# Hybrid decoder layer: RG-LRU gates on array quarters, and a new order of fills, gate sums and norms

## The chip, the cores and the metric

The kernel runs on the 8 NeuronCores of one Trainium2 chip, one sequence of the batch on each, with no traffic between them. The metric is the device time in microseconds of the slowest core, the median of several runs.

## What is computed

x is (8, 2048, 1024), f32. Cut to what matters, for one sequence:

```python
shift, scale, gate = split(silu(c) @ w_ada + b_ada)
h = rms_norm(x, norm_pre) * (1 + scale) + shift
xa, ga, q, k, v, gb = split(h @ w_in)          # 512 columns each
xa = causal_depthwise_conv(xa, conv_w, conv_b) # width 4
r = sigmoid(blockdiag(xa, w_a) + b_a)          # 8 blocks of 64 x 64
i = sigmoid(blockdiag(xa, w_x) + b_x)
a = exp(-8 * r * softplus(-lam))
h_t = a_t * h_{t-1} + sqrt(1 - a_t**2) * (i * xa)_t
ya = rms_norm(h_t * silu(ga), norm_rec)
yb = dilated_attention(rotary(q), rotary(k), v)    # 8 heads of 64, patterns (128,1), (512,4), (2048,16)
yb = rms_norm(yb * silu(gb), norm_att)
out = x + gate * rms_norm(concat(ya, yb) @ w_out, norm_post)
```

## The kernel before

It is written in Bass: each engine has its own stream of instructions in program order, and every dependence is a counting semaphore (wait_ge). Five phases follow one another: the load of x and the adaLN sums (to about 55 us), 16 slots of projections and RG-LRU (to about 320 us), the attention with the rest of the RG-LRU in its first items, the output projection, the store. The change lies in the slots.

**A slot** s stands for the chunk of 512 tokens tc = s//4 and the block of 128 channels cj = s%4 of the RG-LRU. On TensorE it holds gates(s-1) (L518), the projections of xa and ga (in_proj, L481; 8 matmuls each), two fills, the transposes of before(s), the other fills, lru_ss in slots 6, 10 and 14, and the transposes of here(s). **A fill** (L492) is one more block of projection of 8 matmuls, taken from the list FILL (L42): q, v and k in blocks of 128 tokens, g (gb) in blocks of 128 channels by 512 tokens. Slots 0 to 7 have q, v, q, v; slot 8 has k 0 to 2; slots 9 to 12 have k, g, k, g, k; slots 13 to 15 the rest. The projections of all slots take turns in PSUM banks 2 to 5: turn (L446) waits until the projection four before has been read. q and k blocks are read by VectorE's rotary (L1038: two multiplications out of the bank, L1050 and L1052, and a sum, L1056), then transposed by TensorE (L511) and evicted by ScalarE (L787). here(s) are the q and k blocks among the slot's first two fills, before(s) those among the later fills of slot s-1.

**The gates** (L518): xa after the convolution is XC, 128 channels by 512 tokens, f32. Each of r and i is one f32 matmul with a 128x128 block-diagonal weight that holds two 64x64 blocks, into banks 0 and 1 (6 and 7 in slot 15). ScalarE reads them with two Tanh (lru_gates, L719), then lru_decay (L729, two Exp), lru_tanh (L738), lru_sqrt (L746, Ln and Exp); a switch between Tanh and Ln/Exp loads a table, twice a slot. ScalarE's order in slot s: lru_tanh(s-2), evictions of v and g of slot s-1, lru_gates(s-1), evac_xa(s), lru_square(s-3), silu_ga(s), evictions of the first two fills, evac_qk of before(s), lru_decay(s-1), lru_sqrt(s-2), evac_qk of here(s).

**VectorE's order** in slot s (L1079): lru_scan(s-3) (L1011, begins with L1016, which waits for lru_sqrt(s-3)), rotaries of before(s), lru_input(s-2) (L1002), conv(s) (L987), rotaries of here(s), then what is spread over the slots: gate_part (L1059), one of the eight multiply-adds over 128x1024 that sum the third part of w_ada, two in each of slots 6 to 9; x_norm (L913) of the next 512 tokens in slots 0, 2 and 4, which the x_transposes of slots 1, 3 and 5 need; lru_norm (L1031), four operations on 128x512, in slots 7, 11 and 15; gate_row (L1067) in GN_SLOT, 11, where TensorE's gate_sum (L541) also is.

**Weights.** v and k share one buffer (WA[0]), q and g the other (WA[1]). GpSimd issues the loads (L378): in its loop over the slots it waits at s = 7 for all 16 v fills (L414) and loads k, at s = 8 for the last q fill (L417) and loads g, each ahead of tail(s), a copy of three columns. SyncE's queue holds in order the eight gate-weight loads (L341, each from the third on after a gate_part), two rows (L344), the store of v to DRAM for its reordering (L347), and the loads of V2 (L350, after slot 15's ga projection) and V3 (L353).

Of the kernel before, what the change touches and what calls it, by code (L numbers as in the profile page):

```python
# [11 lines left out]
AF = mybir.ActivationFunctionType  # L12
# [29 lines left out]
FILL = [[("q", 2 * s), ("v", 2 * s), ("q", 2 * s + 1), ("v", 2 * s + 1)] for s in range(8)]  # L42
# [4 lines left out]
NS = 16  # L47
# [5 lines left out]
GN_SLOT = 11  # L53
# [5 lines left out]
def build_program():  # L59
# [15 lines left out]
    with contextlib.ExitStack() as st:  # L75
# [369 lines left out]
        def _(pe):  # L445
# [131 lines left out]
            def scores(i):  # L577
# [83 lines left out]
        def _(act):  # L661
# [57 lines left out]
            def lru_gates(s):  # L719
# [183 lines left out]
        def _(dve):  # L903
# [98 lines left out]
            def lru_input(s):  # L1002
# [5 lines left out]
                dve.wait_ge(sem("a_ri"), 2 * s + 2)  # L1008
# [70 lines left out]
            for s in range(NS + 1):  # L1079
# [140 lines left out]
```

## Time and profile before

| | us |
|---|---|
| median of 3 runs | 538.28 (536.48 to 538.51) |
| the profiled execution | 538.2 |
| its span, core 3, the slowest | 536.7 (cores: 527.0 to 536.7) |
| TensorE busy | 418.3 (78%) |
| VectorE busy | 349.8 (65%) |
| ScalarE busy | 337.1 (63%) |
| GpSimd busy | 97.8 (18%) |
| DMA, mean over the span | 102 GB/s |

The profile is of one execution on the slowest core. Busy time of TensorE is modelled, and matmuls overlap, so the step from one group's start to the next's says more than its busy time. The granted clock is the share of TensorE's full clock (2.4 GHz) that it was given; 0.5 is 1.2 GHz. A wait in brackets is the idle time ahead of an instruction and what ended it.

### The profile page before, as it was taken

What the parts mean: (1) busy time and instruction counts of PE and PEld (TensorE: products, weight loads), DVE (VectorE), ACT (ScalarE), POOL (GpSimd) and SP (SyncE); (2) the same over time, 40 slices, a digit from 0 to 9 for tenths busy, and PEclk for the clock granted to TensorE, in tenths of its full rate; (3) what the DMA queues carried; (4) which work ended last, traced back from release to release, by engine and by line L of the source; (5) the groups of instructions that cost most, each with busy time, mean ns of one, the idle gap of its engine ahead of it and who ended that gap; (6) DMA issues with size and microseconds to landing.
All of it is one profiled execution on the core that took longest, in us unless ns stands there. A gap on an engine that the chain in (4) does not pass through costs nothing.

```text
span 536.7 us, 11494 instructions; the slowest of 8 cores (527.0 to 536.7 us)
## 1 busy us (share of the span) xinstructions
PE 418.3 (78%) x4180; PEld 229.0 (43%) x4180; DVE 349.8 (65%) x491; ACT 337.1 (63%) x494; POOL 97.8 (18%) x92
## 2 busy tenths in 40 slices
PE   0025999699799859899998753699999999299993
PEld 0025344354344324344443322476777777034441
DVE  0577567576879968969877364577877786224432
ACT  3202389779688638676668867678888887133331
POOL 1030000000000100000000000124543345135675
PEclk9999999989899979899998895589999999689998
DMA  8999960410202482630000072550000001208996
GB/s 213 341 302 208 210 178 12 106 53 1 78 2 79 82 155 78 159 78 2 1 0 1 1 227 86 75 87 4 3 4 2 4 3 33 90 28 277 302 303 228
DMA packets 15640, 54.95 MB, mean 102 GB/s; under 512 B 1632, under 2 KB 3808, under 8 KB 13920
## 3 DMA queue, kind: packets, MB, share of 16 engines
q1 hardware_dynamic: 12816, 45.81, 27.3%
q0 software_dynamic: 2768, 8.39, 9.8%
q8 instruction: 35, 0.57, 0.4%
q14 instruction: 21, 0.17, 0.1%
HBM read 52.10 MB, written 10.49 MB: 117 GB/s over the span
## 4 chain that ended last, share of the span: by engine, by line
PE 45%; DVE 15%; ACT 15%; DMA 12%; issue 8%; POOL 1%; SPq 1%; DVEq 1%; POOLq 0%; ACTq 0%
PE ps L655 10%; DMA big<-x 10%; PE ps L620 10%; PE ps L508 8%; PE ps L590 7%; PE ps L489 4%; DVE big L1020 3%; DMA big<-w_att 2%; ACT L734 2%; PE ps L503 2%; PE ps L530 2%; DVE big L1050 2%; DVE big L916 2%; ACT big L734 2%; DVE big L1052 2%
## 5 line engine op out<-in xcount | busy, mean ns | idle before, releaser
L508 PE MATMUL ps<-big 128*128 128x512 bf16 x384 | 93.0, 393 | 16.6 <-DMA big<-w_att 8.5
L844 ACT ACTIVATE big<-ps 128x1024 bf16<-128x1024 f32 x76 | 75.3, 1018 | 12.3 <-PE ps L590 11.7
L1115 DVE TENSOR_TENSOR big<-big 128x1024 bf16<-128x1024 bf16 x76 | 67.3, 911 | 23.6 <-ACT big L844 22.6
L620 PE MATMUL ps<-big 128*64 128x32 bf16 (+2 forms) x1784 | 72.6, 243 | 2.3 <-ACT big L764 1.8
L489 PE MATMUL ps<-big 128*128 128x512 bf16 x256 | 62.7, 399 | 8.7 <-ACT big L689 4.3
L508 PEld LDWEIGHTS ps<-big 128*128 128x128 bf16 x384 | 37.4, 100 | 63.0 <-issue 25.5
L590 PE MATMUL ps<-big 64*128 64x32 bf16 (+1 forms) x984 | 51.5, 251 | 16.1 <-ACT big L844 8.1
L655 PE MATMUL ps<-big 128*128 128x512 bf16 x256 | 58.8, 392 | 5.8 <-DVE big L1136 4.5
L620 PEld LDWEIGHTS ps<-big 128*64 128x64 bf16 x1784 | 52.6, 124 | 14.1 <-issue 10.5
L590 PEld LDWEIGHTS ps<-big 64*128 64x128 bf16 x984 | 35.2, 136 | 32.9 <-issue 32.2
L410 POOL COPY big<-big 128x3 f32<-128x3 f32 x16 | 4.0, 247 | 247.1 <-DVE big L998 247.1
L489 PEld LDWEIGHTS ps<-big 128*128 128x128 bf16 x256 | 25.8, 102 | 48.2 <-issue 24.7
L441 POOL TENSOR_TENSOR big<-big 128x1024 f32<-128x1024 f32 x16 | 37.5, 2348 | 34.8 <-DVE big L1164 34.8
L897 ACT ACTIVATE big<-ps 128x1024 bf16<-128x1024 f32 x16 | 16.4, 1024 | 40.8 <-PE ps L655 40.8
L655 PEld LDWEIGHTS ps<-big 128*128 128x128 bf16 x256 | 24.8, 100 | 40.1 <-issue 14.5
L431 POOL TENSOR_TENSOR big<-big 128x512 f32<-128x512 f32 x16 | 27.4, 1711 | 71.4 <-DVE big L1126 71.4
L998 DVE SCALAR_TENSOR_TENSOR big<-big 128x512 f32<-128x512 f32 x48 | 36.1, 751 | 5.3
L530 PE MATMUL ps<-big 128*128 128x512 f32 x64 | 33.6, 650 | 4.9 <-ACT big L764 4.9
L465 PE MATMUL ps<-big 128*128 128x128 bf16 x128 | 11.0, 257 | 33.7 <-DVE big L916 33.6
L503 PE MATMUL ps<-big 128*128 128x512 bf16 x128 | 29.7, 379 | 0.0
L1160 DVE RECIPROCAL big<-big 128x1 f32<-128x1 f32 x16 | 2.6, 164 | 37.6 <-ACT big L899 37.6
L675 ACT ACTIVATE big<-big 128x1024 bf16<-128x1024 f32 x16 | 16.8, 1053 | 16.0 <-DMA big<-x 16.0
(112 smaller groups left out, 618.8 us busy)
## 6 DMA issues: line engine op xcount, KB each, us to landing
big<-x SPq DMA_DIRECT2D x32, 512.0 KB, 6.6
big<-w_ada SPq DMA_DIRECT2D x8, 1024.0 KB, 19.2
out<-big SPq DMA_DIRECT2D x16, 512.0 KB, 4.3
big<-w_att POOLq DMA_DIRECT2D x4, 1024.0 KB, 16.8
big<-w_ada SPq DMA_DIRECT2D x8, 512.0 KB, 5.0
big<-vscr SPq DMA_DIRECT2D x2, 2048.0 KB, 10.5
big<-w_lru POOLq DMA_DIRECT2D x8, 256.0 KB, 27.9
vscr<-big SPq DMA_DIRECT2D x1, 2048.0 KB, 13.3
```

The costliest lines, as they stand in the source:

```text
L431: pool.tensor_tensor(out=YB4[j], in0=TN, in1=sgb[:, j, ch * 512:(ch + 1) * 512], op=ALU.mult).then_inc(sem("p_yb"), 1)
L441: pool.tensor_tensor(out=T5[s], in0=T5[s], in1=xs5[s], op=ALU.add).then_inc(sem("p_add"), 1)
L489: ins = pe.matmul(o, lhsT=WX[g][:, cj, kc, :], rhs=hT[:, kc, tc * 512:(tc + 1) * 512], start=(kc == 0), stop=(kc == 7))
L503: ins = pe.matmul(o, lhsT=W_[:, kc, cj * 128:(cj + 1) * 128], rhs=hT[:, kc, tc * 512:(tc + 1) * 512], start=(kc == 0), stop=(kc == 7))
L508: ins = pe.matmul(o, lhsT=hT[:, kc, i * 128:(i + 1) * 128], rhs=W_[:, kc, :], start=(kc == 0), stop=(kc == 7))
L530: pe.matmul(bank(gate_bank(s, g)), lhsT=wbd[:, g * 4 + cj, :], rhs=XC[s % 2], start=True, stop=True).then_inc(sem("t_gate"), 1)
L590: ins = pe.matmul(bank(sb_ + a, lo, hi), lhsT=lh, rhs=rh, start=True, stop=True)
L620: ins = pe.matmul(of, lhsT=lh, rhs=rh, start=fresh[what, a], stop=False, skip_group_check=True)
L655: ins = pe.matmul(bank(b0 + h), lhsT=yT[:, ec, blk * 128:(blk + 1) * 128], rhs=woutb[:, ec, h * 512:(h + 1) * 512], start=(ec == 0), stop= ...
L844: act.activation(out=Pt[pt], in_=view(ps[:, sb_ * 512:sb_ * 512 + 1], [[512, 2], [1, 512]]), func=AF.Exp, scale=0.125).then_inc(sem("a_e"), 1)
L998: dve.scalar_tensor_tensor(out=C_, in0=X[:, 1 + k:513 + k], scalar=ppc(PP_CONVW + cj * 4 + k), in1=C_, op0=ALU.mult, op1=ALU.add).then_inc ...
L1115: dve.tensor_tensor(out=pv, in0=pv, in1=mview, op=ALU.mult).then_inc(sem("v_p"), 1)
```

## The change

- Gates on quarters: each of the two f32 matmuls becomes two with 64 rows and 64 columns. For r the quarters are the two on the diagonal, for i the other two, so that all four are disjoint. The halves of i come out swapped in their bank; ScalarE reads them back with two Tanh of 64 partitions each instead of one of 128. Its semaphore a_ri now counts three per slot, and the numbers that wait for it follow.
- FILL: slot 6 is v 12, q 12, v 13, v 14 and slot 7 is v 15, q 13, q 14, q 15. Before, they were q 12, v 12, q 13, v 13 and q 14, v 14, q 15, v 15.
- gate_part: two in slot 6, one in 7, none in 8, two in 9, two in 10, one in 11. gate_sum and gate_row go from slot 11 to 12. lru_norm(0) goes from slot 7 to 9, lru_norm(1) from 11 to 13.

```diff
-FILL = [[("q", 2 * s), ("v", 2 * s), ("q", 2 * s + 1), ("v", 2 * s + 1)] for s in range(8)]
+FILL = [[("q", 2 * s), ("v", 2 * s), ("q", 2 * s + 1), ("v", 2 * s + 1)] for s in range(6)]
+FILL += [[("v", 12), ("q", 12), ("v", 13), ("v", 14)], [("v", 15), ("q", 13), ("q", 14), ("q", 15)]]
...
-GN_SLOT = 11
+GN_SLOT = 12
+
+GATE_PART = {6: (0, 1), 7: (2,), 9: (3, 4), 10: (5, 6), 11: (7,)}
+NORM_SLOT = {9: 0, 13: 1, 15: 2}
...
@@ TensorE, gates(s)
-                        pe.wait_ge(sem("a_ri"), 2 * (s - 1) + g + 1)
+                        pe.wait_ge(sem("a_ri"), 3 * (s - 1) + 2 * g + 1)
                     if g == 0 and s >= 6 and (s - 6) % 4 == 0:
                         pe.wait_ge(sem("a_rbc"), 2 * ((s - 6) // 4) + 1)
-                    pe.matmul(bank(gate_bank(s, g)), lhsT=wbd[:, g * 4 + cj, :], rhs=XC[s % 2], start=True, stop=True).then_inc(sem("t_gate"), 1)
+
+                for g in range(2):
+                    for a in range(2):
+                        k0, m0 = 64 * a, 64 * (a ^ g)
+                        ins = pe.matmul(bank(gate_bank(s, g), 0, 512, m0, m0 + 64), lhsT=wbd[k0:k0 + 64, g * 4 + cj, m0:m0 + 64], rhs=XC[s % 2][k0:k0 + 64, :],
+                                        start=True, stop=True)
+                    ins.then_inc(sem("t_gate"), 1)
...
@@ ScalarE, lru_gates(s)
-                act.activation(out=II[s % 2], in_=bank(gate_bank(s, 1)), func=AF.Tanh, scale=0.5, bias=smc(SM_HB + 4 + cj)).then_inc(sem("a_ri"), 1)
+                for a in range(2):
+                    p0, q0 = 64 * a, 64 * (1 - a)
+                    act.activation(out=II[s % 2][p0:p0 + 64, :], in_=bank(gate_bank(s, 1), 0, 512, q0, q0 + 64), func=AF.Tanh, scale=0.5,
+                                   bias=sm[q0:q0 + 64, SM_HB + 4 + cj:SM_HB + 5 + cj]).then_inc(sem("a_ri"), 1)
...
@@ VectorE, the loop over slots
-                if 6 <= s < 10:
-                    gate_part(2 * (s - 6))
-                    gate_part(2 * (s - 6) + 1)
+                for kc in GATE_PART.get(s, ()):
+                    gate_part(kc)
                 if s in XN_SLOT:
                     x_norm(XN_SLOT[s])
-                if s >= 7 and (s - 7) % 4 == 0:
-                    lru_norm((s - 7) // 4)
+                if s in NORM_SLOT:
+                    lru_norm(NORM_SLOT[s])
...
@@ kernel(), on the host
-            wbd[0:64, g, cj, 0:64] = w[2 * cj]
-            wbd[64:128, g, cj, 64:128] = w[2 * cj + 1]
+            for a in range(2):
+                m0 = 64 * (a ^ g)
+                wbd[64 * a:64 * a + 64, g, cj, m0:m0 + 64] = w[2 * cj + a]
...
-    pp_shared[:, PP_BX:PP_BX + 4] = col(b_rg_x[0], 4)
+    pp_shared[:, PP_BX:PP_BX + 4] = np.roll(col(b_rg_x[0], 4), 64, axis=0)
```

## Rows read from the trace of the kernel before

**Rows 1.** TensorE's waits, 60 to 320 us: us in total, times, longest.

```profile
PE ps L508 <- DMA big<-w_att: 8.5, 1, 8.5
...
PE ps L508 <- DVE big L1052: 8.1, 5, 3.0
...
PE ps L530 <- ACT big L764: 4.9, 3, 3.0
...
PE ps L465 <- DVE big L916: 2.9, 3, 1.1
```

**Rows 2.** Timeline of TensorE, slots 6 to 8: start, us, instructions, [wait, releaser].

```profile
167.53 1.96 PE L530 MATMUL ps<-big 128*128 128x512 f32 x4 [1.21 <-ACT big L764]
...
176.45 3.62 PE L508 MATMUL ps<-big 128*128 128x512 bf16 x16
...
180.13 1.94 PE L530 MATMUL ps<-big 128*128 128x512 f32 x4
...
194.06 5.00 PE L508 MATMUL ps<-big 128*128 128x512 bf16 x16 [8.54 <-DMA big<-w_att]
```

**Rows 3.** Timeline of GpSimd, the issue of k's weights.

```profile
180.62 0.53 POOL L378 DMA_DIRECT2D big<-w_att  x1 [16.93 <-PE ps L508]
```

**Rows 4.** Windows: length, busy of each engine, granted clock, DMA share, GB/s.

```profile
85.00:97.00 12.00, 12.00 (x60) 5.66 (x59) 6.27 (x10) 11.33 (x19) 0.18 (x1) 1.00 0.00 0
...
176.00:182.00 6.00, 6.00 (x31) 2.93 (x30) 5.62 (x8) 5.38 (x8) 1.38 (x3) 1.00 0.03 4
...
182.00:194.00 12.00, 3.52 (x17) 1.38 (x15) 10.92 (x17) 5.57 (x9) 0.40 (x1) 0.84 0.97 183
```

**Rows 5.** Timeline of VectorE: the start of slots 7 to 13.

```profile
167.41 0.68 DVE L1016 TENSOR_TENSOR big<-big 128x512 f32<-128x512 f32 x1
...
184.45 0.68 DVE L1016 TENSOR_TENSOR big<-big 128x512 f32<-128x512 f32 x1
...
204.77 0.69 DVE L1016 TENSOR_TENSOR big<-big 128x512 f32<-128x512 f32 x1
...
219.15 0.68 DVE L1016 TENSOR_TENSOR big<-big 128x512 f32<-128x512 f32 x1
...
236.84 0.69 DVE L1016 TENSOR_TENSOR big<-big 128x512 f32<-128x512 f32 x1 [3.55 <-ACT big L751]
...
255.95 0.68 DVE L1016 TENSOR_TENSOR big<-big 128x512 f32<-128x512 f32 x1
...
271.67 0.69 DVE L1016 TENSOR_TENSOR big<-big 128x512 f32<-128x512 f32 x1 [1.58 <-ACT big L751]
```

**Rows 6.** Timeline of TensorE: second projection of slots 10 and 12.

```profile
223.54 2.96 PE L489 MATMUL ps<-big 128*128 128x512 bf16 x8 [2.00 <-DVE big L1052]
...
260.33 1.89 PE L489 MATMUL ps<-big 128*128 128x512 bf16 x8 [1.29 <-DVE big L1052]
```

**Rows 7.** Groups by form: line, tile, count | busy us, mean ns | idle before.

```profile
L1065 DVE SCALAR_TENSOR_TENSOR big<-big 128x1024 f32<-128x1024 f32 x7 | 9.0, 1282 | 0.4
...
L1035 DVE SCALAR_TENSOR_TENSOR big<-big 128x512 bf16<-128x512 bf16 x16 | 10.9, 745 | 0.0
```

**Rows 8.** Groups by form: the gates, on TensorE and ScalarE.

```profile
L530 PE MATMUL ps<-big 128*128 128x512 f32 x64 | 33.6, 650 | 4.9 <-ACT big L764 4.9
...
L726 ACT ACTIVATE big<-ps,big 128x512 f32<-128x512 f32 x16 | 10.9, 682 | 0.0
```

**Rows 9.** Timeline of TensorE in the attention: L590 scores, L620 values.

```profile
405.59 0.63 PE L620 MATMUL ps<-big 128*64 128x128 bf16 x10
...
409.51 0.40 PE L590 MATMUL ps<-big 64*128 64x128 bf16 x8
...
409.84 1.06 PE L620 MATMUL ps<-big 128*64 128x128 bf16 x16
```

**Rows 10.** ScalarE's waits, 60 to 320 us.

```profile
ACT big L785 <- PE ps L503: 17.9, 9, 3.7
```

**Rows 11.** Timeline of ScalarE: the attention's first exp.

```profile
325.23 1.02 ACT L844 ACTIVATE big<-ps 128x1024 bf16<-128x1024 f32 x1
```

More of the change, by code:

```diff
@@ L525, in gates @@
                     elif s >= 1:
-                        pe.wait_ge(sem("a_ri"), 2 * (s - 1) + g + 1)
+                        pe.wait_ge(sem("a_ri"), 3 * (s - 1) + 2 * g + 1)
                     if g == 0 and s >= 6 and (s - 6) % 4 == 0:
                         pe.wait_ge(sem("a_rbc"), 2 * ((s - 6) // 4) + 1)
-                    pe.matmul(bank(gate_bank(s, g)), lhsT=wbd[:, g * 4 + cj, :], rhs=XC[s % 2], start=True, stop=True).then_inc(sem("t_gate"), 1)
+                for g in range(2):
[4 more added lines that the diff above has]
+                    ins.then_inc(sem("t_gate"), 1)
             def lru_ss(tc, b):
                 pe.wait_ge(sem("a_sq"), 4 * tc + 4)
-                pe.wait_ge(sem("a_ri"), 2 * (4 * tc + 5) + 1 if b == 0 else 2 * NS)
+                pe.wait_ge(sem("a_ri"), 3 * (4 * tc + 5) + 1 if b == 0 else 3 * NS)
                 for cj in range(4):
@@ L582, in scores @@
                 elif i == 0:
-                    pe.wait_ge(sem("a_ri"), 2 * (NS - 1))
+                    pe.wait_ge(sem("a_ri"), 3 * (NS - 1))
                 else:
@@ L725, in lru_gates @@
                 act.wait_ge(sem("t_gate"), 2 * s + 2)
-                act.activation(out=II[s % 2], in_=bank(gate_bank(s, 1)), func=AF.Tanh, scale=0.5, bias=smc(SM_HB + 4 + cj)).then_inc(sem("a_ri"), 1)
+                for a in range(2):
+                    p0, q0 = 64 * a, 64 * (1 - a)
+                    act.activation(out=II[s % 2][p0:p0 + 64, :], in_=bank(gate_bank(s, 1), 0, 512, q0, q0 + 64), func=AF.Tanh, scale=0.5,
+                                   bias=sm[q0:q0 + 64, SM_HB + 4 + cj:SM_HB + 5 + cj]).then_inc(sem("a_ri"), 1)
             def lru_decay(s):
                 cj = s % 4
-                act.wait_ge(sem("a_ri"), 2 * s + 1)
+                act.wait_ge(sem("a_ri"), 3 * s + 1)
                 if s >= 2:
@@ L739, in lru_tanh @@
                 cj = s % 4
-                act.wait_ge(sem("a_ri"), 2 * s + 1)
+                act.wait_ge(sem("a_ri"), 3 * s + 1)
                 if s < NS - 1:
@@ L1007, in lru_input @@
                 dve.wait_ge(sem("v_a2"), s + 1)
-                dve.wait_ge(sem("a_ri"), 2 * s + 2)
+                dve.wait_ge(sem("a_ri"), 3 * s + 3)
                 dve.scalar_tensor_tensor(out=TT, in0=II[s % 2], scalar=1.0, in1=XC[s % 2], op0=ALU.add, op1=ALU.mult).then_inc(sem("v_u"), 1)
```

## The prediction, made before the changed kernel ran

> **What bounds the kernel now.** I read the share of busy time first (the table above: no engine is full), then TensorE's waits between 60 and 320 us, where all of the edit lies [rows 1]. The reader is to see that they are few: one wait of 8.5 us for a weight load, 8.1 us in five waits for L1052, VectorE's second read of a projection bank in rotary(), 4.9 us for the Ln of lru_rstd (L764), and 2.9 us in three for x_norm (L916). The timeline of TensorE around the first shows its place: slot 8 starts with gates(7) at 180.13, and k 0 starts only at 194.06, 8.54 us after the input projections were done, at the low clock (5.00 us for 16 matmuls, where q 15 and v 15 with one transpose behind them take 3.68 from 176.45 to 180.13, so 1.73 a fill) [rows 2]. GpSimd issues k's load at 180.62, as it waited for v 15, the last fill of slot 7 [rows 3]; g's load is next in its queue and has nothing to wait for by then. The load of k is thus 13.4 us under way. The windows say why it is so long: next to nothing moves until 182 (4 GB/s), then 183 GB/s at a DMA share of 0.97 until 194, for gate weights and g's load besides k's [rows 4].
>
> From slot 8 on the order of time is set by a loop. VectorE starts slot s at t(s) with the scan, then the rotaries of before(s); the second input projection waits for the first of these (it takes that bank), then come fills, transposes, ScalarE's evictions, decay and sqrt, and the sqrt releases VectorE's next slot. The starts t(7) to t(13) are 167.41, 184.45, 204.77, 219.15, 236.84, 255.95, 271.67 [rows 5]. Slot lengths: 17.0, 20.3, 14.4, 17.7, 19.1, 15.7 us. The brackets tell which are VectorE's own work (no wait ahead of t(8), t(9), t(10), t(12)) and which the loop's (t(11) and t(13) wait for the sqrt). So the loop takes 15.7 us at full clock and 17.7 in slot 10, where a wait of 2.00 us was followed by slow matmuls (2.96 us for 8, against 1.89 after a wait of 1.29) [rows 6].
>
> **VectorE's work, slot by slot.** One gate part is 1.28 us, one of lru_norm's four operations 0.745, less 0.06 of overlap each, so a norm is 2.7 [rows 7]. Slot 9 was unstalled: 14.4 us with two rotaries and two gate parts. Slot 11: 19.1 with three rotaries, a norm and the gate row (I take 2.6 for its four operations, from what is left). So three rotaries make 13.8, two 11.8, one rotary 2.06, the rest of a slot 7.7. With the new order: slot 7 has one rotary and one gate part, 11.0 (was 17.0). Slot 8 has four rotaries (q 14, q 15, k 0, k 1) and no gate part, 15.9 (was 16.4 of work and 3.9 of waits, 20.3). Slot 9 gets a norm, 11.8+2.6+2.7 = 17.1 (was 14.4). Slot 10: 13.8+2.6 = 16.4. Slot 11: 15.1, below the loop, so 15.7. Slot 12: gate row, 16.4. Slot 13: norm, 16.6, of which only the last 2.7 are new and lie behind all that TensorE waits for. The work is not less: 6 us of it leave slot 7 for slots 8 to 13. What pays is that slots 7 and 8 were late.
>
> **The gates.** Before, a gates() is two matmuls of f32, each of which the trace shows as two passes, 64 in all, 650 ns each with its tail [rows 8]; four of them occupy 1.77 us from 180.13 to the input projections, 0.43 us a pass [rows 2]. Now there are four matmuls on quarters, eight passes of 512 columns. No row shows f32 on quarters. The nearest are bf16. Eight matmuls of 64 rows and 128 columns take 0.40 us with their tail, ten on 64 output columns (eight of 128 and two of 512) 0.63 us, where one after another, at the 216 ns that 512 columns take in a fill, they would need 0.43 and 0.86 [rows 2, 9]. So row halves overlap, and column halves too. Sixteen of the latter need 1.06 us for as many columns as the ten, as each has its own weights: eight f32 weight loads a slot can bind as well. Of the 0.40 us, 0.22 is streaming in four pairs; from the 0.18 left I take 0.12 for a change of tiling, two per gates(). Bounds for gates(): all four quarters at once, 2x0.43+0.24 = 1.1 us, a gain of 0.67; nothing at once, 8x0.43+0.24 = 3.7, a loss of 1.9. Between them stands a staircase: if matmuls start in program order and the second pass of a quarter waits for its first, only the second pass of one and the first of the next overlap, five steps of 0.43 and 0.24: 2.4 us, a loss of 0.6. I take 1.1, as both kinds of halves overlap in the attention, and keep 2.4 as the main rival. The Trainium skill, "TensorE: Matmul & The Clock Gate", Part 3: Packing small matmuls — row/col tiling, says that different tiles run at once but that matmuls start and end strictly in program order; by that rule the staircase is what one gets from two-pass f32, and the sum would be 532 and not 529. No row here has two passes of one quarter in a row.
>
> Waits: both of gates()'s waits for ScalarE now stand ahead of all four matmuls; those readers belong to the slot before and are long done, so nothing.
>
> **ScalarE** does II in two halves of 64 partitions. A 128x512 activation there is 682 ns [rows 8], about 0.57 from start to start once the overlap with the next is taken off. A half has the same 512 columns: I take +0.57 a slot (bounds 0.3 if partitions counted, 0.7), 9 us in all. From slot 9 on it lies ahead of evictions of g for which ScalarE waits on TensorE, 17.9 us in nine waits [rows 10], so nothing. In slots 1 to 6 ScalarE is full with the squares of x (11.33 of 12.00 us from 85 to 97) [rows 4], and its chain ends in x_norm, for which TensorE waits 2.9 us in three transposes [rows 1]. There the extra 0.57 falls on the path five times (gates 0 to 4), 2.9 us, less the little that ScalarE still waits there (0.67 of 12 us): I take half, +1.5 us by slot 6 (bounds 0.5 and 2.9). The gain of the gates in slots 1 and 3 to 6 goes into waits for x_norm, rotary and L764 that are there already; only slots 2 and 7 keep it.
>
> **The k weights.** gates(6) starts at 167.53+1.5 = 169.0; then 1.1, the projections 3.45, v 15 1.73: it ends at 175.3 instead of 179.9. The load is issued 0.75 later, 176.0. TensorE needs it after three q fills (5.2), a transpose (0.2), gates (1.1) and projections (3.45): 185.3. How long it takes is bounded by 13.4 from above [rows 3] and, for 1 MB alone at 183 GB/s with the 1.4 us before the first bytes, 7.1 from below [rows 4]. It now has the queue to itself for 5 us, as g's load waits for q 15 and one gate-weight load comes at 180; I take 9.3: it lands at 185.3. The 8.5 us wait goes, the slow matmuls behind it too. The cover is thin: each us over 9.3 is a us of waiting.
>
> **What is late next** is VectorE: t(7) = 167.41+1.5 = 168.9, +0.5 for an eviction that it now catches up with, +11.0: t(8) = 180.4. +15.9: t(9) = 196.3 (was 204.77; the loop over k 1's transposes and the sqrt ends at about 194.5). +17.1: t(10) = 213.4 (was 219.15). Here TensorE's slot is five fills, two projections, three transposes and the gates, 8.6+3.5+0.7+1.1 = 13.9 us, so that it idles some 3 us per slot, in one piece ahead of the second projection, and a slow clock behind it makes the loop 17.7: I take 17.0 for slot 10 and slot 12, halfway between 16.4 and 17.6. t(11) = 230.4, t(12) = 246.1, t(13) = 263.1 instead of 271.67: 8.6 us earlier. In slots 14 and 15 TensorE leads ScalarE to g 14, so the gates give 0.67 twice; in the hand-over to the attention ScalarE alone is the chain, from gates(15) to the first exp at 325.23 [rows 11], and the second half costs 0.57. Gain 0.8. On SyncE's queue the store of v stands behind the gate weights and now leaves with slot 11's gate part, at about 246; V2's load, which must follow it, waits for slot 15's gate projection anyway, at about 290, so the 40 us between cover it. On GpSimd's queue tail(7) now stands behind a shorter wait, tail(8) behind one for q 15 that ends sooner than its own. Attention and tail: no change.
> Sum: 8.6+0.8 = 9.4; 538.2-9.4 = 528.8, rounded 529. The profiled execution's 538.2 is the median's 538.3; its span, 536.7, lies 1.5 below, and that offset I leave.
>
> **Rivals.**
> 1. Staircase, gates 2.4 us: v 15 0.5 to 1 later, slots 14 and 15 lose 1.3 instead of gaining 1.3, but slots 10 and 12 have a shorter idle piece: 532. For it: passes come in pairs. Against: halves overlap.
> 2. The k load still takes 13.4 us: it lands at 189.4, 4.1 late; k 1's transposes, evictions and the sqrt push t(9) to 200: 533. For it: both loads are on one queue. Against: g is 5 us behind now.
> 3. The clock falls in every slot from 10 to 12: 3x17.7 instead of 49.7, and some in slot 9: 533 to 534. The wait moves from the DMA to a slow TensorE.
> 4. Slower: quarters don't overlap in f32, gates take 3.7 us. Then slots 2 and 7 bear 1.9 each and slots 1, 4 and 6 half of it once their waits are used up (6.7), slots 14 and 15 another 3.9 and gates(15) 1.9; with 8.6 of gain at t(13) left, less some of the 6.7: 541. It decides from about 3 us per gates().
> 5. The waits in slots 1 to 6 swallow ScalarE's half and slots 10 and 12 stay at full clock: 526.
>
> **Chances.** Forecast 0.42; staircase 0.26; late load 0.10; clock 0.10; slower 0.06; the more favourable case 0.06. A measurement of this kernel tells 0.5%, 2.7 us, from no change. Rivals 1 to 3 lie 4 to 6 us below 538.3 and two of them together reach within 2.7. Faster 0.81, same 0.12, slower 0.07. The range takes in the staircase with a late load at its upper end and case 5 at its lower: 525.5 to 536.
>
> **What would show it.** Right: PEld and matmuls of L530's successor within 1.1 us per slot; no wait of 3 us or more for w_att; VectorE's L1065 spread; t(8) near 180 and t(9) near 196; the span from t(9) to t(13) as long as before, 67 us; the first exp near 316. Wrong: gates of 2.4 or 3.7 us; a wait for w_att of 4 us; starts of slots 10 to 13 17.7 apart with a granted clock near 0.6 to 0.8; x_norm(3) more than 2 us later than before. If t(9) comes at 196 and the exp no earlier than 320, the loop and not the load was the bound.

## The result, and the profile of the changed kernel

The changed kernel takes 533.47 us (median of 20 runs) where the kernel before takes 538.18: the ratio is 0.993 (95% interval 0.991 to 0.995), about 3.6 us faster (the two medians are 4.7 apart). 529.0 had been forecast. (Ratios here leave out runs in which the cores of a die were held at a lower clock: e7's rests on the two left of six, and as every run of e6 has cores at such a clock, its text says what it is read from.)

| | before | after |
|---|---|---|
| the profiled execution, its span | 538.2, 536.7 | 533.0, 531.5 (core 2; cores 529.1 to 531.5) |
| TensorE busy | 418.3 (78%) | 401.8 (76%) |
| VectorE busy | 349.8 (65%) | 348.6 (66%) |
| ScalarE busy | 337.1 (63%) | 351.2 (66%) |

Line numbers of after: gates L538, in_proj L493, fills L512 (g: L507), x_transpose L469, transposes of q and k L519, lru_gates L734 (r) and L738 (the halves of i), evac_xa L720, x_norm L929, VectorE's first line of a slot L1029, rotary L1065 and L1069, Ln of lru_rstd L777.

TensorE's waits of after, 60 to 320 us, in total, times, longest [rows 1]:

```profile
PE ps L512 <- DVE big L1065: 9.2, 6, 2.9
...
PE ps L519 <- DVE big L1069: 8.3, 4, 3.7
PE ps L469 <- DVE big L929: 6.6, 3, 2.7
PE ps L493 <- DVE big L1065: 5.4, 3, 2.8
PE ps L538 <- ACT big L777: 4.9, 3, 3.1
...
PE ps L469 <- ACT big L699: 1.7, 3, 0.9
```

The wait of 8.5 us for w_att is gone. What is there instead: the wait for x_norm has grown from 2.9 to 6.6 us and has a second one beside it (L699, the eviction of the x_transposes, 1.7), and the transposes wait 8.3 us for the rotary.

Timeline of TensorE of after, slots 7 and 8 [rows 2], and of GpSimd, the issue of k's and g's weights [rows 3]:

```profile
170.68 1.09 PE L538 MATMUL ps<-big 64*64 64x512 f32 x8 [1.05 <-ACT big L777]
171.93 3.40 PE L493 MATMUL ps<-big 128*128 128x512 bf16 x15 [0.16 <-issue]
175.16 7.07 PE L512 MATMUL ps<-big 128*128 128x512 bf16 x32
...
183.38 1.09 PE L538 MATMUL ps<-big 64*64 64x512 f32 x8
...
188.29 1.89 PE L512 MATMUL ps<-big 128*128 128x512 bf16 x8 [0.27 <-DVE big L1065]
```

```profile
177.60 0.66 POOL L382 DMA_DIRECT2D big<-w_att  x1 [10.60 <-PE ps L512]
182.78 0.53 POOL L382 DMA_DIRECT2D big<-w_att  x1 [1.73 <-PE ps L512]
```

k's load leaves 3.0 us earlier than before, as v 15 is the first fill of slot 7, and g's follows 5.2 us later. k's load took 8.4 us from issue to landing (8.1 to 11.1 over the eight cores), and k 0 starts at 188.29 with no wait for it. On three other cores TensorE waits 0.9 to 1.1 us.

Timeline of VectorE of after, the start of slots 7 to 13 [rows 5]:

```profile
170.71 0.68 DVE L1029 TENSOR_TENSOR big<-big 128x512 f32<-128x512 f32 x1
...
177.59 0.55 DVE L1007 TENSOR_SCALAR big<-big 128x512 f32<-128x512 f32 x1 [2.09 <-ACT big L720]
...
183.90 0.68 DVE L1029 TENSOR_TENSOR big<-big 128x512 f32<-128x512 f32 x1
...
200.22 0.68 DVE L1029 TENSOR_TENSOR big<-big 128x512 f32<-128x512 f32 x1
...
217.25 0.68 DVE L1029 TENSOR_TENSOR big<-big 128x512 f32<-128x512 f32 x1
...
233.89 0.68 DVE L1029 TENSOR_TENSOR big<-big 128x512 f32<-128x512 f32 x1
...
249.61 0.69 DVE L1029 TENSOR_TENSOR big<-big 128x512 f32<-128x512 f32 x1 [0.39 <-ACT big L764]
...
266.07 0.68 DVE L1029 TENSOR_TENSOR big<-big 128x512 f32<-128x512 f32 x1
```

The second row is the start of conv(7), which waits 2.09 us for evac_xa. Slot 7 starts 3.3 us later than before, slot 9 4.6 and slot 13 5.6 us earlier. The attention's first exp (L857) begins at 320.97, 4.26 earlier [rows 11].

Groups by form of after, the gates on TensorE and the halves of i on ScalarE [rows 8]:

```profile
L738 ACT ACTIVATE big<-ps,big 64x512 f32<-64x512 f32 x32 | 21.9, 683 | 0.8
L538 PE MATMUL ps<-big 64*64 64x512 f32 x128 | 19.2, 672 | 5.1 <-ACT big L777 4.9
```

Timeline of TensorE of after, core 0, the last transposes of slot 13 and the start of slot 14:

```profile
280.79 0.38 PE L519 MATMUL ps<-big 128*128 128x128 bf16 x4 [2.17 <-DVE big L1069]
281.28 1.09 PE L538 MATMUL ps<-big 64*64 64x512 f32 x8
282.30 3.63 PE L493 MATMUL ps<-big 128*128 128x512 bf16 x16
```

From the start of the gates to that of the input projections it is 1.02 us now (281.28 to 282.30), 1.77 before. On the slowest core, core 2, it seems to be 1.25 (170.68 to 171.93), but only 15 of the 16 matmuls of the projections are in its trace there (x15): the record of the first is missing, and the 0.16 us of "issue" stand in its place. The next group starts at the same distance from the gates on both cores (170.68 to 175.16 on core 2, 4.48 us; 5.24 before), so a slot's gates are 0.75 us shorter.

Half an activation takes 683 ns, as long as a whole one (682). In the timeline of ScalarE, slot 4, first of before, then of after:

```profile
122.13 0.69 ACT L724 ACTIVATE big<-ps,big 128x512 f32<-128x512 f32 x1
122.71 0.68 ACT L726 ACTIVATE big<-ps,big 128x512 f32<-128x512 f32 x1
123.28 0.60 ACT L710 ACTIVATE big<-ps 128x512 f32<-128x512 f32 x1
```

```profile
123.54 0.69 ACT L734 ACTIVATE big<-ps,big 128x512 f32<-128x512 f32 x1
124.25 1.39 ACT L738 ACTIVATE big<-ps,big 64x512 f32<-64x512 f32 x2
125.67 0.60 ACT L720 ACTIVATE big<-ps 128x512 f32<-128x512 f32 x1
```

From the Tanh of r to evac_xa it was 1.15 us and is 2.13: the second instruction costs 0.98 us a slot, not the 0.57 of the forecast. Whole instructions start 0.58 apart, and every step of the three in after is 0.71.

### The profile page after: what moved, and what is told of

The parts are those of the page before. It is cut to its first block, busy times and chain, and to the rows that moved or that the text cites. A ratio compares the mean times of both kernels' runs of the same rounds, so it can differ in the third digit from the quotient of the medians.

```text
span 531.5 us, 11607 instructions; the slowest of 8 cores (529.1 to 531.5 us)
## 1 busy us (share of the span) xinstructions
PE 401.8 (76%) x4213; PEld 218.6 (41%) x4244; DVE 348.6 (66%) x491; ACT 351.2 (66%) x510; POOL 98.2 (18%) x92
## 4 chain that ended last, share of the span: by engine, by line
PE 42%; ACT 18%; DVE 16%; DMA 10%; issue 10%; SPq 1%; DVEq 1%; POOLq 0%; POOL 0%; ACTq 0%
PE ps L630 11%; DMA big<-x 10%; PE ps L665 10%; PE ps L600 7%; PE ps L512 5%; PE ps L493 4%; DVE big L1033 3%; ACT L747 2%; PE ps L507 2%; DVE big L1063 2%; ACT big L857 2%; DVE big L1065 2%; ACT big L747 2%; DVE big L1029 2%; ACT big L685 2%
## 5 line engine op out<-in xcount | busy, mean ns | idle before, releaser
L512 PE MATMUL ps<-big 128*128 128x512 bf16 x381 | 90.9, 389 | 9.4 <-DVE big L1065 9.2
L857 ACT ACTIVATE big<-ps 128x1024 bf16<-128x1024 f32 x76 | 75.5, 1018 | 12.2 <-PE ps L600 11.5
L493 PE MATMUL ps<-big 128*128 128x512 bf16 x242 | 62.0, 409 | 12.3 <-DVE big L1065 5.4
L665 PE MATMUL ps<-big 128*128 128x512 bf16 x251 | 57.2, 385 | 6.1 <-DVE big L1148 4.5
L512 PEld LDWEIGHTS ps<-big 128*128 128x128 bf16 x384 | 37.1, 99 | 54.6 <-issue 16.1
L630 PEld LDWEIGHTS ps<-big 128*64 128x64 bf16 x1784 | 51.9, 122 | 15.2 <-issue 11.5
L493 PEld LDWEIGHTS ps<-big 128*128 128x128 bf16 x256 | 25.2, 104 | 55.8 <-issue 34.1
L665 PEld LDWEIGHTS ps<-big 128*128 128x128 bf16 x256 | 24.5, 99 | 39.3 <-issue 12.9
L469 PE MATMUL ps<-big 128*128 128x128 bf16 x128 | 10.7, 253 | 39.0 <-DVE big L929 37.2
L507 PE MATMUL ps<-big 128*128 128x512 bf16 x124 | 29.4, 379 | 0.2
L685 ACT ACTIVATE big<-big 128x1024 bf16<-128x1024 f32 x16 | 16.7, 1049 | 15.7 <-DMA big<-x 15.7
L469 PEld LDWEIGHTS ps<-big 128*128 128x128 bf16 x128 | 9.5, 116 | 42.5 <-issue 42.5
## 6 DMA issues: line engine op xcount, KB each, us to landing
vscr<-big SPq DMA_DIRECT2D x1, 2048.0 KB, 13.4
```

Source lines behind the costliest of these rows:

```text
L493: ins = pe.matmul(o, lhsT=WX[g][:, cj, kc, :], rhs=hT[:, kc, tc * 512:(tc + 1) * 512], start=(kc == 0), stop=(kc == 7))
L507: ins = pe.matmul(o, lhsT=W_[:, kc, cj * 128:(cj + 1) * 128], rhs=hT[:, kc, tc * 512:(tc + 1) * 512], start=(kc == 0), stop=(kc == 7))
L512: ins = pe.matmul(o, lhsT=hT[:, kc, i * 128:(i + 1) * 128], rhs=W_[:, kc, :], start=(kc == 0), stop=(kc == 7))
L630: ins = pe.matmul(of, lhsT=lh, rhs=rh, start=fresh[what, a], stop=False, skip_group_check=True)
L665: ins = pe.matmul(bank(b0 + h), lhsT=yT[:, ec, blk * 128:(blk + 1) * 128], rhs=woutb[:, ec, h * 512:(h + 1) * 512], start=(ec == 0), stop= ...
L685: act.activation(out=xn[b], in_=xs[b], func=AF.Square, accum_out=smc(SM_SS + 4 * tc + b)).then_inc(sem("a_ss"), 1)
```

## The experiments

After the trace the question was where the rest of the expected gain went. Theory A: the halves of i; each lies on the chain of ScalarE that ends in x_norm. Theory B: the order itself brings less than was thought, as slots 9 to 12 get the work of slot 7. Later there was a third, C: the gates on quarters bring nothing, or cost.

In the table the times are medians over the eight cores of one profiled execution, each in us after the core's own start of gates(0), so that the load of x is out of it; t(s) is the start of VectorE's slot s as in [rows 5], and hand-over is the time from t(13) to the first exp. e1 to e4, e5 to e8 and e9 to e12 are three chips, each with its own runs of before.

| kernel | t(7) | t(8) | t(9) | t(13) | exp | hand-over | ratio (95%) |
|---|---|---|---|---|---|---|---|
| before | 98.8 | 115.9 | 136.5 | 202.7 | 256.4 | 53.6 | 1 |
| after | 102.8 | 116.0 | 132.4 | 198.9 | 252.1 | 52.7, 54.9 | 0.993 (0.991-0.995) |
| e1 order only | 98.8 | 111.0 | 127.3 | 193.4 | 245.6 | 52.1 | 0.980 (0.978-0.981) |
| e2 quarters only | 102.7 | 119.8 | 137.6 | 203.3 | 256.5 | 53.3 | 1.003 (1.000-1.005) |
| e3 FILL only | 98.9 | 115.2 | 134.5 | 200.0 | 253.2 | 53.6 | 0.995 (0.994-0.996) |
| e4 spread only | 99.0 | 113.5 | 135.2 | 203.4 | 254.9 | 52.2 | 0.996 (0.995-0.997) |
| e5 one Tanh | 99.1 | 111.3 | 127.7 | 194.5 | 248.4 | 53.9 | 0.987 (0.985-0.990) |
| e6 i on r's quarters, 4 cores | 103.0 | 116.0 | 132.4 | 199.4 | 253.1 | 53.7 | 1.015, see e6 |
| e7 halves, whole gates | 102.8 | 115.9 | 132.2 | 199.0 | 251.4 | 53.4 | 0.990 (0.987-0.992) |
| e8 sums earlier | 98.9 | 110.6 | 126.9 | 192.1 | 242.8 | 50.5, 53.4 | 0.977 (0.975-0.979) |
| e9 r twice | 98.8 | 111.1 | 127.5 | 193.8 | 246.2 | 52.5 | 0.979 (0.978-0.981) |
| e10 order again | 98.7 | 110.9 | 127.2 | 193.3 | 245.5 | 52.2 | 0.978 (0.977-0.980) |
| e11 one Tanh again | 98.6 | 110.8 | 127.2 | 194.0 | 247.9 | 53.9 | 0.983 (0.981-0.985) |
| e12 sums earlier again | 99.1 | 110.7 | 127.1 | 192.4 | 243.0 | 50.5, 53.5 | 0.975 (0.974-0.976) |

The cores of one kernel lie within 1.6 us of each other at t(7), but for one core each of e4 and e5, 2.4 and 2.7 us above their medians; two numbers under hand-over are two groups of cores, and in before, e2, e3, e4 and e7 one or two cores have a hand-over 1.4 to 3.2 us shorter than the median. The ratio goes by the slowest core. The column t(7) has only two values, 98.6 to 99.1 where i is one Tanh and 102.7 to 103.0 where it is two, whatever the gates and the order.

### The parts one at a time

**e1**, the kernel before with the new order and nothing else:

```diff
+FILL += [[("v", 12), ("q", 12), ("v", 13), ("v", 14)], [("v", 15), ("q", 13), ("q", 14), ("q", 15)]]
+GN_SLOT = 12
+GATE_PART = {6: (0, 1), 7: (2,), 9: (3, 4), 10: (5, 6), 11: (7,)}
+NORM_SLOT = {9: 0, 13: 1, 15: 2}
```

> The changed order of fills, gate parts, sums and norms, with the gates and their two Tanh as before. Theory A (the second half-Tanh costs 0.98 us a slot, lands on the path in slots 1 to 6 and in the hand-over to the attention, and the quarters give nothing back): VectorE's slot 7 starts at 167.4 as before (changed kernel 170.7), slot 9 near 196, slot 13 near 262, first exp near 315.5, time 527 to 529, so faster than both. Theory B (the quarters pay for their Tanh, and the loss against the forecast came from the new order itself): slot 7 at 167.4 but slots 7 to 13 no shorter than in the changed kernel and a hand-over as long, time 532 to 534.

528.28 us, a gain of 2.0% or 11 us, three times that of the whole change. Theory B falls: the order brings more than the forecast gave the whole change. Of the 8.5 us wait for k's weights 1.0 is left on the slowest core, and the wait for x_norm stays at 3.1 us.

**e2**, the kernel before with the gates on quarters and the halves of i:

```diff
+k0, m0 = 64 * a, 64 * (a ^ g)
+ins = pe.matmul(bank(gate_bank(s, g), 0, 512, m0, m0 + 64), lhsT=wbd[k0:k0 + 64, g * 4 + cj, m0:m0 + 64], rhs=XC[s % 2][k0:k0 + 64, :],
...
+p0, q0 = 64 * a, 64 * (1 - a)
+act.activation(out=II[s % 2][p0:p0 + 64, :], in_=bank(gate_bank(s, 1), 0, 512, q0, q0 + 64), func=AF.Tanh, scale=0.5,
```

> The kernel before with the gates on quarters and the two half-Tanh alone. Theory A: +3.3 us at VectorE's slot 7, the wait for k's weights as long as before (8 us and more), +1.3 from slot 13 to the first exp, time 541 to 543, slower than before. Theory B: gates gain 0.5 us a slot where TensorE leads, time 536 to 539.

540.79 us, ratio 1.003: in the old order halves and quarters cost 1.5 us. t(7) is 3.9 us later and the first exp 0.1 (medians). 2.8 of the 3.9 go in slot 8, where the wait for the weights shrinks from 8.5 us to 7.1, and 0.5 more in slots 9 to 12. The new order has no such cover: between e1 and e7 the delay at t(7) is still there at t(13).

**e3** takes only FILL, **e4** only the slots of gate parts, norms and gate row (their diffs are the first and the last three lines of e1's).

> The kernel before with the new order of v and q in slots 6 and 7 alone; gate parts, gate sum and norms stay in their slots. Both theories: k's weights land 8 to 9 us after their issue, no wait for them. If the load is what paid: slot 9 starts near 201 (204.8 before), as VectorE still has two gate parts and a norm in slot 7 and two parts in slot 8, and time 533 to 535. If VectorE's slots 7 and 8 alone were the bound, the time stays within 1 us of 538.

> The kernel before with gate parts, gate sum and norms in their new slots alone; the fills stay. The wait for k's weights stays (8 to 9 us), so slot 9 starts at 204 at the earliest, and VectorE's extra work in slots 9 to 13 leaves slot 13 at 271 to 272: 537.5 to 539. If the spreading paid by itself: 534 to 536.

0.5% and 0.4%, where both together give 2.0%. The table shows why. In e3 there is no wait for w_att any more, but VectorE still has two gate parts and a norm in slot 7 and two gate parts in slot 8: slot 7 lasts 16.3 us and slot 8 19.3, where e1 has 12.2 and 16.3. In e4 slot 7 lasts 14.5, but slot 8 21.7, and the waits of TensorE on its slowest core say for what:

```profile
PE ps L511 <- DMA big<-w_att: 8.2, 1, 8.2
```

Two causes held the same slots, and each edit removes one. The work moved into slots 9 to 12 is free only behind an early slot 8: t(9) to t(13) lasts 68.2 us in e4 and 66.1 in e1. (e4 also has the 1.4 us in the hand-over that e1 has and e3 hasn't.)

### What the second Tanh costs

**e5**, the kernel after with i in one instruction:

```diff
-for a in range(2):
-    p0, q0 = 64 * a, 64 * (1 - a)
-    act.activation(out=II[s % 2][p0:p0 + 64, :], in_=bank(gate_bank(s, 1), 0, 512, q0, q0 + 64), func=AF.Tanh, scale=0.5,
-                   bias=sm[q0:q0 + 64, SM_HB + 4 + cj:SM_HB + 5 + cj]).then_inc(sem("a_ri"), 1)
+act.activation(out=II[s % 2], in_=bank(gate_bank(s, 1)), func=AF.Tanh, scale=0.5, bias=smc(SM_HB + 4 + cj)).then_inc(sem("a_ri"), 1)
```

> The changed kernel, with i read out of its bank by one Tanh of 128 partitions instead of two of 64, so that the halves of i stay swapped (the output is not the reference's for that reason); gates on quarters as in the change. Theory A (the second Tanh is the cost): VectorE's slot 7 at 167.5 or sooner (170.7 with two), slot 13 to the first exp 52 to 53.5 us (54.9 with two), time 526.5 to 528.5, as good as the gates before or 1 us better. Theory B (the quarters on TensorE lose it, by a low clock or by changes of tiling): 531 to 533.5 as with two.

**e7**, e1 with i in two halves that are not swapped, the gates on the whole array:

```diff
-act.activation(out=II[s % 2], in_=bank(gate_bank(s, 1)), func=AF.Tanh, scale=0.5, bias=smc(SM_HB + 4 + cj)).then_inc(sem("a_ri"), 1)
+for a in range(2):
+    p0 = 64 * a
+    act.activation(out=II[s % 2][p0:p0 + 64, :], in_=bank(gate_bank(s, 1), 0, 512, p0, p0 + 64), func=AF.Tanh, scale=0.5,
+                   bias=sm[p0:p0 + 64, SM_HB + 4 + cj:SM_HB + 5 + cj]).then_inc(sem("a_ri"), 1)
```

> The new order of fills, gate parts, sums and norms, gates on the whole array as before, and only the Tanh of i in two halves of 64 partitions. Theory A: the whole loss of the change against the order alone comes back: VectorE's slot 7 at 170 to 171, slot 13 to the first exp 53.5 us and more, time 532 to 535 against 528.3 without the halves. Theory B: 528.5 to 530.

(e11 is e5 once more on another chip, as e10 is e1 and e12 is e8.) Taking the second Tanh away (e5, e11) brings the ratio from 0.993 to 0.987 and 0.983; adding it to e1 (e7) brings it from 0.980 to 0.990. So it costs 0.6 to 1.0%, 3 to 5.5 us, and the table shows where: 4.0 us at t(7) between e1 and e7, 5.6 at t(13), and 1.3 in the hand-over of most cores. Theory A is right as far as it goes. The timeline of ScalarE in e7, slot 4:

```profile
122.98 0.69 ACT L728 ACTIVATE big<-ps,big 128x512 f32<-128x512 f32 x1
123.57 1.38 ACT L732 ACTIVATE big<-ps,big 64x512 f32<-64x512 f32 x2
124.97 0.60 ACT L714 ACTIVATE big<-ps 128x512 f32<-128x512 f32 x1
```

1.99 us to evac_xa without the crossing and 2.13 with it, against 1.15: of the 0.98 us a slot 0.84 is the price of a second instruction and 0.14 that of the swap. Behind a half the next instruction starts 0.70 later, where whole ones follow after 0.58.

The Trainium skill, "ScalarE: Activation LUTs", What ACT_TABLE_LOAD costs, has an activation run at one element a cycle in each lane: 683 ns for 64 partitions and 682 for 128 agree. It has instructions in a row overlap by about 93 ns; the whole ones here do, by 0.11 us (0.69 long, 0.58 apart), and what follows a half doesn't.

But e5 doesn't come back to e1. With one Tanh and gates that are 0.75 us shorter in every slot, theory A wanted it faster than e1. It is slower by 0.7%: the quarters cost something too.

### What the quarters cost

**e6**, the kernel after with i on the same two quarters as r, the halves straight:

```diff
-k0, m0 = 64 * a, 64 * (a ^ g)
+k0, m0 = 64 * a, 64 * a
```

> The changed kernel with i on the same two diagonal quarters as r, so that its halves come out in place and the two half-Tanh go straight across. If quarters overlap only when they are disjoint: r's pair and i's pair follow one another, gates take 1.9 to 2.0 us a slot instead of 1.1. If what matters is only that neighbours differ: below 1.6. If crossing the partitions is what makes a half-Tanh start 0.71 us after the one before, they now follow in 0.57 and the time is 531 to 532; if two instructions of any kind cost that, it stays at 0.71 and the time at 533 to 535.

It is read on cores 2, 3, 6 and 7 of its profiled execution, which have a granted clock of 0.911; the ratio of 1.015 is that of the others, with 0.871 to 0.903. Its core 2, timeline of TensorE in slot 1:

```profile
67.43 1.93 PE L538 MATMUL ps<-big 64*64 64x512 f32 x8
69.52 3.40 PE L493 MATMUL ps<-big 128*128 128x512 bf16 x15 [0.16 <-issue]
73.64 1.05 PE L469 MATMUL ps<-big 128*128 128x128 bf16 x16 [0.71 <-DVE big L929]
```

The first record of the projections is missing here too: with it, as on cores 3, 6 and 7, the gates take 1.87 us where disjoint quarters take 1.02. So in the kernel after the pairs of r overlap with those of i, as well as the two of each pair. The 0.85 us more cost next to nothing: these four cores have spans of 531.1 to 531.8, after's eight 529.1 to 531.5. In after the wait for x_norm that follows is 1.56 instead of 0.71. ScalarE does as in e7: it reaches evac_xa 1.99 us after the Tanh of r (slot 4), so that the 0.14 are indeed the price of the swap.

For theory C there were now two readings: the form of the quarters costs (small weight loads, the change of tiling), or the time in which TensorE is idle does. **e9** puts the missing work back in the form of the quarters: e5 with r's two products issued twice.

```diff
 for g in range(2):
-    for a in range(2):
+    for a in (0, 1, 0, 1)[2 * g:]:
```

> The order of the kernel after, one Tanh over 128 partitions for i, gates on quarters, and the two products of r issued twice (same operands, same bank), so that a slot's gates last about 1.25 + 0.55 = 1.8 us again, as long as on the whole array (1.77), but in quarters. The halves of i stay swapped, so the output is not the reference's. If the shorter gates cost time because TensorE then waits longer for x_norm and for the other engines, and issues its next matmuls at a low granted clock: this added work costs nothing or even gives some of it back, 528.3 to 530.8 us (ratio 0.979 to 0.986), with the wait for x_norm ahead of the x_transposes nearer 1.1 than 2.2 us. If the cost of the quarters lies in their form (small weight loads, the change of tiling): the two more passes add to it, 531 to 534 us (ratio above 0.987).

> The order alone once more (new FILL, GATE_PART, norm and g-norm slots; gates and Tanh as in the kernel before), beside the same kernel with gates on quarters on the same chip. Quarters cost time even with one Tanh: this one is 2 to 4 us shorter than that one, 528 us. Quarters cost nothing and the difference seen so far lay between chips: the two are within 1 us of each other.

> The order of the kernel after with gates on quarters and one Tanh over 128 partitions for i (halves left swapped, so the output is not the reference's), once more beside the order alone on the same chip. Quarters cost time: 530.8 us, ratio 0.987. Quarters save what the forecast said, 0.52 us in each of 11 slots: 522 to 525 us, ratio 0.972.

On one chip: e10 527.33 us (0.977 to 0.980), e11 530.09 (0.981 to 0.985), e9 527.77 (0.978 to 0.981). e11 repeats that quarters with one Tanh are slower than the whole array, by 2.8 us this time (4.0 between e1 and e5). And e9, which does everything e11 does and two more products a slot, is 2.3 us **faster** than it. The mean over all cores of the runs kept, less exposed to a single core, has the same order: 523.9 us in e10, 526.3 in e11, 524.9 in e9. So most of the cost of the quarters is not in their form, which e9 has too, but in the lack of work. (Whether the added work itself keeps the clock, or only the later start of what follows it, e9 doesn't separate.) Windows of 280 to 300 us (as in rows 4: length, busy of each engine, granted clock, DMA share, GB/s) and the timeline of TensorE behind gates(14), of e10, e11 and e9 in turn:

```profile
280.00:300.00 20.00, 16.89 (x66) 7.04 (x67) 12.15 (x19) 16.06 (x25) 0.19 (x1) 0.91 0.00 1
```

```profile
290.64 2.73 PE L534 MATMUL ps<-big 128*128 128x512 f32 x4 [3.01 <-ACT big L768]
293.16 4.58 PE L493 MATMUL ps<-big 128*128 128x512 bf16 x16
...
301.03 1.88 PE L534 MATMUL ps<-big 128*128 128x512 f32 x4
```

```profile
280.00:300.00 20.00, 16.55 (x65) 6.48 (x65) 10.84 (x17) 14.95 (x24) 0.19 (x1) 0.80 0.00 0
```

```profile
292.01 1.98 PE L538 MATMUL ps<-big 64*64 64x512 f32 x8 [3.11 <-ACT big L774]
294.33 5.25 PE L493 MATMUL ps<-big 128*128 128x512 bf16 x15 [0.34 <-issue]
...
302.96 1.09 PE L538 MATMUL ps<-big 64*64 64x512 f32 x8
```

```profile
280.00:300.00 20.00, 16.88 (x75) 6.75 (x74) 11.94 (x19) 17.04 (x25) 0.19 (x1) 0.91 0.00 1
```

```profile
291.93 3.07 PE L538 MATMUL ps<-big 64*64 64x512 f32 x12 [3.12 <-ACT big L774]
294.93 4.14 PE L493 MATMUL ps<-big 128*128 128x512 bf16 x16
...
302.45 1.93 PE L538 MATMUL ps<-big 64*64 64x512 f32 x12
```

All three wait about 3 us for the Ln of lru_rstd, and behind it the clock is low. In e11 the quarters run through in 1.98 us and the projections get the low clock for 5.25 us (15 records of 16); in e9 they take 4.14. From gates(14) to gates(15) it is 10.39 us in e10, 10.95 in e11 and 10.52 in e9.

More is lost one slot earlier. Timeline of TensorE around gates(13), of e11 and then e9:

```profile
276.03 0.38 PE L519 MATMUL ps<-big 128*128 128x128 bf16 x4 [2.18 <-DVE big L1066]
...
277.94 4.91 PE L493 MATMUL ps<-big 128*128 128x512 bf16 x15 [0.33 <-issue]
```

```profile
276.93 0.38 PE L519 MATMUL ps<-big 128*128 128x128 bf16 x4 [1.34 <-DVE big L1066]
...
279.14 3.63 PE L493 MATMUL ps<-big 128*128 128x512 bf16 x16
```

Where the gates are short, TensorE waits longer for the rotary (2.18 us against 1.34, and 1.53 in e10), and in e11 the projections behind that are slow. From gates(13) to gates(14) it is 14.5 us in e10, 15.5 in e11 and 14.7 in e9. Both recur on every core: the hand-over takes 52.1 to 52.2 us on all sixteen cores of e1 and e10, 53.8 to 53.9 on all sixteen of e5 and e11, and 52.5 on the eight of e9. Of the 2.4 us between e10 and e11 at the first exp (245.5, 247.9) 1.7 come about there, 1.0 of them between gates(13) and gates(14) and 0.6 between gates(14) and gates(15), and 0.7 before t(13). In the slots before, the 0.75 us a slot is simply lost in waits: those for x_norm, the rotary (ahead of the projections) and the Ln last 2.9, 2.7 and 4.6 us in e10 and 4.8, 4.3 and 4.9 in e11.

The one core of e5 that is 2.7 us late at t(7), its slowest, shows the low clock in slot 1 too (timelines of TensorE, first that core, then e1; the second row is a fill of eight matmuls):

```profile
74.39 1.05 PE L469 MATMUL ps<-big 128*128 128x128 bf16 x16 [2.19 <-DVE big L926]
75.48 3.19 PE L512 MATMUL ps<-big 128*128 128x512 bf16 x8
```

```profile
75.25 1.05 PE L469 MATMUL ps<-big 128*128 128x128 bf16 x16 [1.09 <-DVE big L920]
76.34 1.89 PE L512 MATMUL ps<-big 128*128 128x512 bf16 x8
```

A long wait doesn't always bring it: in slot 10 of the kernel after, one of 2.82 us is followed by 1.89 us for eight matmuls, where [rows 6] have 2.00 and 2.96. Timeline of TensorE of after, slot 10:

```profile
221.63 1.89 PE L493 MATMUL ps<-big 128*128 128x512 bf16 x8 [2.82 <-DVE big L1065]
```

The kernel after shows both on its own cores: after the same wait of 2.17 us ahead of gates(13), cores 0, 3, 4 and 7 keep the full clock (core 0 above: 3.63 us for the projections, 14.6 to gates(14)), and the other four don't (4.98 us on core 2, 15.5 to gates(14)). What decides it in a given place stays open.

### A faster version

**e8** and **e12** are e1 with more of the gate sums ahead of slot 7 and the second norm a slot later:

```diff
-GATE_PART = {6: (0, 1), 7: (2,), 9: (3, 4), 10: (5, 6), 11: (7,)}
-NORM_SLOT = {9: 0, 13: 1, 15: 2}
+GATE_PART = {5: (0, 1), 6: (2, 3), 7: (4,), 9: (5,), 10: (6,), 11: (7,)}
+NORM_SLOT = {9: 0, 14: 1, 15: 2}
```

> The order alone, gates and Tanh as before, and gate parts 0 and 1 in slot 5, 2 and 3 in slot 6, 4 in slot 7, 5 to 7 in slots 9 to 11, the norm of slot 13 in slot 14. If VectorE's own work bounds slots 9 to 13: slot 9 lasts 15.9 instead of 17.2, slot 10 15.7 instead of 16.7, time 525.5 to 527. If the loop over TensorE and ScalarE holds them anyway, or slot 5 has no room: 528 and more.

> The order alone with more gate sums ahead of slot 7 (partial sums in slots 5, 5, 6, 6, 7, 9, 10, 11) and the second norm one slot later, beside the order alone on the same chip. If the sums of slots 9 to 11 still delay VectorE there: 1.3 us shorter than the order alone, ratio 0.977. If it only moved the load: no difference.

e8 takes 525.87 us (0.975 to 0.979). Beside e10 on one chip e12 is 525.07 us against 527.33 (0.974 to 0.976 against 0.977 to 0.980): t(13) comes 0.9 us earlier, 0.7 of it in slot 10 (16.0 us instead of 16.7), and the hand-over takes 50.5 us on six cores and 53.5 on two. So the larger part of the gain is not the one that was looked for. The cores part behind gates(14), after the same wait of 3.01 us for the Ln: on the six the gates and the projections then run at full clock and gates(15) follows after 8.7 us, on the two they don't and it follows after 11.7. Why is open. e12 is the fastest of all, 13.7 us below the 538.76 of before on that chip, with the gates and the Tanh as they were.

## Why the prediction was right or wrong

The direction and the mechanism that it named first were right, and 3.6 us of gain stand against 9.2 forecast. On the profiled executions it is 5.2 against 9.4, so 4.2 us are missing. The table compares the slowest core of each.

| step | forecast | measured |
|---|---|---|
| wait for w_att | 0 | 0 |
| k's load, issue and length | 176.0, 9.3 | 177.60, 8.4 |
| gates to projections, a slot | 1.1 | 1.02 |
| second Tanh, a slot | 0.57 | 0.98 |
| t(7) | 168.9 | 170.7 |
| slot 7 | 11.5 | 13.2 |
| slots 8 to 12 | 82.7 | 82.2 |
| t(13) to first exp | 0.8 less | 1.3 more |
| first exp to the end of the span | no change | 0.9 less |

The misses are 1.8 (t(7)), 1.7 (slot 7), -0.5, 2.1 (hand-over) and -0.9: 4.2.

**k's weights: right.** Issued early, alone on the queue for 5 us, landed in time; rival 2 (13.4 us) did not come. e1 shows how thin the cover is: on its slowest core the load takes 10.8 us, and TensorE waits 1.0.

**VectorE sets slots 8 to 12: right.** The lengths forecast were 15.9, 17.1, 17.0, 15.7 and 17.0 us, those measured 16.3, 17.0, 16.6, 15.7 and 16.5. Rival 3 (17.7 in each at a low clock) did not come.

**The gates on quarters: the size right, the gain lost.** 1.02 us stand against 1.1; rival 1's staircase of 2.4 us and rival 4's 3.7 did not come. The prediction had turned a rule of the Trainium skill ("TensorE: Matmul & The Clock Gate", Part 3: Packing small matmuls — row/col tiling), that matmuls start and end strictly in program order, into that staircase, together with the premise that the second pass of a quarter waits for its first. The staircase isn't there; whether matmuls end in order no run here shows, as their ends are modelled. The step that failed is "so the gates give 0.67 twice" in slots 14 and 15. 0.75 is saved in each, but TensorE then waits longer and gets a low clock: e11's hand-over is 1.7 us longer than e10's. Only the four cores of after that keep the clock ahead of gates(14) have the gain, 52.7 us against the 53.4 of most cores of e7, which has two Tanh for i as well. Rival 3 had that mechanism in slots 10 to 12; it sits in the hand-over.

**The second Tanh: the step that failed first.** "I take +0.57 a slot (bounds 0.3 if partitions counted, 0.7)" was the distance of whole instructions; with halves it is 0.98, outside the bounds. "I take half, +1.5 us by slot 6" gave half of it a cover that isn't there: between e1 and e7, where nothing else differs, t(7) moves by 4.0 us, nearly five times the 0.84 that the second Tanh costs there, and t(8) by 4.9: it lies on the path in full, five times, and not half. (By the slowest cores t(7) is only 3.3 us later, as that of before is itself 0.6 behind its median.) The forecast had the wait for x_norm as the place of the cost, and took the 0.67 us that ScalarE waits in twelve as if they were slack in the chain. That it costs nothing from slot 9 on holds roughly: from t(9) to t(13) e7 and e1 differ by 0.7 us, and the rest of the 5.6 at t(13) is there by t(9).

**Slot 7** was forecast at 11.0+0.5, and the 11.0 of VectorE's work was right: 13.2 less the wait of 2.09 us for evac_xa is 11.1. The step that failed is "+0.5 for an eviction that it now catches up with". e1 and e11 wait 1.1 us there, so 1.1 comes with the new order alone and 1.0 is the second Tanh once more.

**The hand-over** was to gain 0.8. e10 has 52.1 us from t(13) to the exp, e11 53.9, e7 53.4, after 54.9 and before 53.6. So the order alone gives 1.4, which the forecast hadn't; alone, the halves take 1.3 and the quarters 1.7 of it back. The two don't simply add up: of after's eight cores three, the slowest among them, have 54.9, but four have 52.7 and one 51.9. That 52.7 lies as far below before's 53.6 as was forecast is luck, as the order's 1.4 is in it. Little of this reaches the end: from the first exp to the end the three take 209.9 to 210.5 us and the four 211.8 to 212.2, and the spans of these seven are 530.3 to 531.5. The 2.1 and the -0.9 of the sum above belong together.

**What was missing as a whole** is that the forecast priced the order, the gates and the Tanh as one sum and never asked what the order would do alone. Its own terms already held a hint: it charged the second Tanh 1.5 and 0.57 us and credited the gates, whose swapped halves need that Tanh, with 0.67 twice. So the two edits that go together were a small loss by its own numbers, carried by the order.

## What to carry to other kernels

Price each edit of a change by itself, and run the one that carries the gain without the rest: here the order alone is worth 11 us, and two edits that save 0.75 us of TensorE a slot give some 7 of them back. An instruction split in two over partitions costs a second instruction; count its whole step, and where an engine is full no wait covers it. Time saved on an engine that then waits for another is not only lost: the granted clock of what follows can be lower too, so that added work makes the kernel faster (e9 against e11). And count the records of a group before reading a small gap: one missing matmul looked like 0.2 us of cost.

## What the runs showed of the hardware that was not expected

- Four f32 matmuls on disjoint 64x64 quarters, eight passes of 512 columns, take 1.09 us at full clock, 1.02 to the next start; on only two quarters 1.93, and 1.87 to the next start (e6); two on the whole array 1.77 to the next start. No change of tiling shows as a gap where all records are there.
- Activations of 64 partitions by 512 take 683 ns, as those of 128 do, and the next instruction starts 0.70 us later, not 0.58.
- Single cores lie 2.4 to 2.7 us behind the median of their execution after six slots (one of e4, one of e5), and the hand-over of one kernel comes in two lengths 2.2 to 3.0 us apart (after, e8, e12); in e8 and e12 the two part where the clock behind gates(14) stays or falls. Whoever looks for half a per cent can't see it on the slowest core alone; medians over the cores agree within 0.5 us from chip to chip (e1 and e10, e5 and e11, t(7) to t(13) and exp).
